# Second block: the memory's key-value projection moved from behind the token projection to in front of it

## Chip, core and metric

One Trainium2 chip, one of its NeuronCores. The metric is the device time of one execution in microseconds (us). Before the change it is 3353.66 us (median of 3 runs, 3353.45 to 3354.75).

## What is computed

A two-layer first block (mixer and MLP) produces 512 tokens of width 1024. A second block of two layers follows. Its first layer projects the normed tokens by `a_w_in_2`, and beside them 256 rows of a memory, which depend on no token, by `mem_w_kv_2`:

```python
h = rms_norm_2(x, a_norm[l])
proj = h @ a_w_in[l]
q, k, v, qm, gate = jnp.split(proj, [...], axis=-1)
...
kvm = rms_norm_2(mem, mem_norm[l]) @ mem_w_kv[l]
km, vm = jnp.split(kvm, 2, axis=-1)
```

Queries and keys of both are normed per head and, those of the tokens, rotated; attention, a SiLU gate and an output projection follow.

## The kernel before

Tokens and memory lie in tiles of 128 rows: tiles 0 to 3 are tokens, 4 and 5 are the memory. A product in float32 is made of three matmuls in the rounded type: each operand is split into a rounded part ("hi") and the rest ("lo"), and hi·hi, hi·lo and lo·hi are summed in PSUM.

**Weights** come through a ring of two slots. A list of streams (L3545 on) fixes their order, and `gemm` (L319) works through one stream: SP issues the load of slot s as soon as the matmuls that last read s are done, and at the end of a stream it issues the two first loads of the next one (`first_loads`, L310). A weight in the ring is split in four pieces. `project2` (L2365) has VectorE do both halves of that, a cast (L400) and a subtraction (L404). Only the first slot behind the MLP is different (`given=True`): ScalarE rounds it (L2134) and GpSimd subtracts (L2224) as parts of the MLP's own program, in front of token tile 1's remainder on GpSimd.

**The MLP's end** (`mlp`, L1924). VectorE adds the last outputs to each token tile and norms it twice, tile after tile. ScalarE scales the tile (L2147), TensorE turns it (L725), ScalarE places it with the gains (L750) and rounds it (L743), GpSimd makes the remainder (L758). The memory's two tiles went through this in the middle of the MLP's last products. TensorE is in `last_turn` (L2357) by then: 20 filler transposes (L716), and the turn of the last token tile (3) behind group 0 of the token projection. ScalarE's program places and rounds tile 3 ahead of any evacuation of the projection.

**The second block's entry** (`second_block`, L3354) then has these stages on TensorE, in this order:

1. Token projection: 8 slots of 320 columns, 4 groups (token tiles) of 24 matmuls each, into `P2`. Group results go through 4 PSUM banks; a group waits for the evacuation (ScalarE, L2392) of the group four before it.
2. Memory projection: 2 slots of 256 columns, 2 groups of 24 matmuls each, into `MK[0]`.
3. Gates (`normed_heads`, L3509, and `features`, L2398): 2 slots of 512 columns, 8 groups of 24 matmuls, 512 wide. ScalarE rounds the first slot (L3534) behind the last evacuation of the projection in front of it; GpSimd subtracts its pieces (L404), and rounds and subtracts the second slot.
4. Attention, whose TensorE part waits for the heads to be normed.

VectorE, beside that: head norms of the token queries and keys inside the last token slots; when the tokens are evacuated, `gained` (L2480, two products of 3072 columns) and `turned` (L953 to L958, the rotation); then, when the memory is evacuated as well, the norms of the memory heads and query heads (L2460 to L2480). Every one of those products reads two operands in SBUF.

Of the kernel before, what the change touches and what calls it, by code (L numbers as in the profile page):

```python
# [20 lines left out]
D = 1024  # L21
KD = D // P
S, M = 512, 256
T = S + M
XT, CT, NT = S // P, M // P, T // P
# [6 lines left out]
KV_COLS = 256 + ROT + 2 * KVH * HD  # L32
# [76 lines left out]
def build(nc, A, out):  # L109
    ctx = ExitStack()  # L110
    with ctx:
# [15 lines left out]
        def signal(name):  # L127
            return Signal(ctx.enter_context(nc.semaphore(name)))
# [23 lines left out]
        def view(at, *shape):  # L152
            n = int(np.prod(shape))
            v = U[:, at:at + n]
            if len(shape) == 2:
                return v.rearrange("p (a b) -> p a b", b=shape[1])
            if len(shape) == 3:
                return v.rearrange("p (a b c) -> p a b c", b=shape[1], c=shape[2])
            return v
# [30 lines left out]
        evac_done = signal("evac_done")  # L190
# [13 lines left out]
        ht_ready = signal("ht_ready")  # L204
# [59 lines left out]
        def stream(n, parts, issue):  # L264

            streams.append((n, parts, issue))
# [4 lines left out]
        def slot(s, k, n, at=0):  # L271
            return ring[s][:, at:at + k * n].rearrange("p (k n) -> p k n", n=n)

        def columns(w, k, width, base=0):
            def issue(sp, s, load):
                return [sp.dma_start(slot(s, k, width), rows(w, k)[:, :, ds(load * width + base, width)])]
            return issue
# [440 lines left out]
        def turn_tile(pe, p, n, xn, bank, warm=0):  # L718

            if n >= 2:  # L720
                pe.wait_ge(turn_taken.sem, p.taken + n - 1)
            keep_warm(pe, bank, warm)
            pe.wait_ge(xn_ready.sem, p.xn + n + 1)
            for k in range(KD):
                last = pe.transpose(ps[:, bank + k // 4, k % 4 * P:(k % 4 + 1) * P], xn[:, k * P:(k + 1) * P], ident[:, :])  # L725
            last.then_inc(turn_done.sem, 1)
# [1197 lines left out]
        def mlp(l, nq, mix, wo_done_at):  # L1924
# [24 lines left out]
            more = l + 1 < DEPTH  # L1949
# [5 lines left out]
            gained = tile_gained.n  # L1955

            next_hi = (PROJECT_W if more else A_W)[0]
            next_n = KD * (KV_COLS // 2 if more else 320)

            def next_piece(q):  # L1960
                return slice(q * next_n // 4, (q + 1) * next_n // 4)
# [300 lines left out]
        P2 = view(0, XT, 2560)  # L2262
        MK = [X[:, XT:NT, 0:512], view(18432, CT, 512)]
# [87 lines left out]
        A_W = [rounded_view(f"a_w_hi{s}", "U", 21504 + s * 4096, 4096) for s in range(SLOTS)]  # L2351
# [5 lines left out]
        def last_turn(pe, g, at, xn):  # L2357

            if g == 0:
                pe.wait_ge(z_taken.sem, z_taken.n)  # L2360
                keep_warm(pe, 4, 20)
            if g == at:
                turn_tile(pe, now, NT - 1, xn, 2)

        def project2(tiles, width, src, dst, w_hi=None, join=True, ready=None, bank=0, behind=None, beside=None,  # L2365
                     gain=None, by=("vector", "vector"), between=None, given=False):

            n0 = len(tiles)  # L2370

            def mms(s, g, d):
                t = tiles[g]
                tokens = slice(t * P, (t + 1) * P)
                if w_hi:
                    pairs = [p for k in range(KD) for p in parts(part_of(src[0], k, tokens), part_of(src[1], k, tokens),
                                                                *weight_parts(s, w_hi, width, k, 0, width))]
                else:
                    pairs = [(src[:, k, tokens], slot(s, KD, width)[:, k, :]) for k in range(KD)]
                return [(bank + d, width, pairs)]  # L2380

            def evac(b, n):
                @b.scalar
                def _(act):
                    def body(i):
                        for s in range(2):
                            for g in range(n0):
                                d = s * n0 + g
                                if beside:
                                    beside(act, i * 2 + s, g)  # L2390
                                act.wait_ge(mm_done.sem, i * (2 * n0) + mm_done.n + d + 1)
                                act.activation(dst[:, g, ds(i * (2 * width) + s * width, width)],  # L2392
                                               ps[:, bank + d % 4, 0:width], ACT.Copy).then_inc(evac_done.sem, 1)
                    loop(n, body)
            gemm(n0, mms, evac, 4, (by, KD * width, w_hi, 4, (gain, gain)) if w_hi else None, join, ready, behind=behind,
                 between=between, given=given)
# [956 lines left out]

        def second_block():  # L3354
            def ready(pe, g):
                last_turn(pe, g, 1, view(32448, D))
                pe.wait_ge(ht_ready.sem, now.ht + CT + g + 1)

            split_ht2 = HT_HI, HT_LO
            qk = heads(P2[:, :, 0:2 * DIFF_W])  # L3360
            differential = HeadNorms([(qk[:, :, 0:12], gains64[:, 0, :]), (qk[:, :, 12:24], gains64[:, 1, :])],
                                     [qk[:, :, 0:12], qk[:, :, 12:24]])
            taken = evac_done.n

            def behind(dve, slot_index):

                if slot_index == 5:
                    dve.wait_ge(evac_done.sem, taken + 5 * XT)
                    differential.squares(dve, [0])
                elif slot_index == 6:  # L3370
                    differential.squares(dve, [1])
                    differential.means(dve)
                elif slot_index == 7:
                    differential.normed(dve)

            def beside(act, slot_index, g):
                if slot_index == 6 and g == 2:
                    differential.root(act)
            project2(range(XT), 320, split_ht2, P2, A_W, False, ready, 4, behind, beside, given=True)
            project2(range(XT, NT), 256, split_ht2, MK[0], A_W, False, None, 4)  # L3380
            nc.vector.wait_ge(evac_done.sem, evac_done.n - 2 * CT)
            differential.gained(nc.vector)
            differential.turned(nc.vector)
            constants_load(0)
            normed_heads(4, split_ht2, GT[0], A_W, [(heads(P2[:, :, 3 * DIFF_W:]), gains64[:, 2, :]),
                                                    (heads(MK[0][:, :, 0:MEM_W]), gains64[:, 3, :])])
            entry = softmaxes(0, P2[:, :, 3 * DIFF_W:], Out(0))

            values_and_entry(entry)
            split_b = B_HI, B_LO  # L3390
            def mem_placed(pe, g):
                if g in (0, 2):
                    pe.wait_ge(turn_taken.sem, entry.p.taken + XT + 1 + g // 2)

            def banks_free(pe, g):
                if g == 0:
                    pe.wait_ge(evac_done.sem, evac_done.n)
            features(3, split_b, K6, ACT.Copy, B_W, hi=K6H, lo=K6L, gain=2, join=False, ready=mem_placed)
            memory_and_queries(split_b, entry)
            norms = HeadNorms([(heads(QM2), gains64[:, 4, :]), (heads(MK[1][:, :, 0:MEM_W]), gains64[:, 5, :])], [])  # L3400
            made = evac_done.n

            def behind(dve, slot_index):
                if slot_index == 0:
                    dve.wait_ge(evac_done.sem, made)
                    norms.squares(dve, range(2))
                    norms.means(dve)
                    norms.normed(dve)
                    norms.gained(dve)
                    dve.sem_inc(heads_normed.sem, 1)  # L3410

            def beside(act, g):
                if g == 1:
                    norms.root(act)
            heads_normed.n += 1
            features(3, split_b, Q6, ACT.Copy, B_W, beside=beside, hi=Q6H, lo=Q6L, scale=HD ** -0.5, gain=3, join=False,
                     behind=behind)
            constants_load(1)
            features(4, split_b, GT[1], ACT.Silu, B_W, join=False, gain=3, ready=banks_free)
            out = Out(1)  # L3420
            softmaxes(1, QM2, out)
            sticks(out)
# [119 lines left out]
            stream(8, 6, gates_issue(l))  # L3542


        stream(8, 1, columns(A["a_w_in_2"][0], KD, 320))  # L3545
        stream(2, 1, columns(A["mem_w_kv_2"][0], KD, 256))
        stream(2, 1, columns(A["a_w_in_2"][0], KD, 512, A_IN - D))
        stream(2, 1, columns(A["a_w_out_2"][0], KD, 512))
        def memory_issue(sp, s, load):
# [11 lines left out]
        now = first_ht()  # L3561
        for l in range(DEPTH):
# [17 lines left out]
            now = mlp(l, nq, mix, wo_done_at)  # L3580
# [52 lines left out]
```

## Time and profile before

| | |
|---|---|
| median of 3 runs | 3353.66 us |
| the profiled execution, its time | 3359.32 us |
| its span | 3357.5 us |
| TensorE clock granted, mean | 0.98 |
| busy share of the span | TensorE 93%, VectorE 61%, ScalarE 31%, GpSimd 30% |
| matmuls of `gemm` (L374) on the chain that ended last | 14% of the span |

Times in the trace count from the span's start. "PE" is TensorE, "DVE" VectorE, "ACT" ScalarE, "POOL" GpSimd. A row's first two numbers are its start and its length in us; in brackets stands the idle time in front of it and what ended that. The matmuls' lengths overlap, since they are pipelined, so their pace is read from start to start.

### The profile page before, as it was taken

Reading aid. Unit: us, or ns where it says so; the run is one execution under the profiler, and the core shown is the slowest. Engines: PE = TensorE matmul, PEld = TensorE weight load, DVE = VectorE, ACT = ScalarE, POOL = GpSimd, SP = SyncE. Lnnn points to the kernel's source line nnn. Section 1 sums busy time; section 2 is a strip of 40 time slices with the busy share of each in tenths; the row PEclk is TensorE's granted clock in tenths of the full one; section 3 lists DMA queues with packets and bytes.
Section 4 is the critical chain, followed back from the end, with each engine's and each line's share of the span. In section 5 each row is a group of like instructions: output and inputs, shape, how many; then the busy total and the mean of one; then the engine's idle time right before and its main releaser. Section 6 shows DMA issues by size and latency. Waiting matters only on the chain.

```text
span 3357.5 us, 39973 instructions
## 1 busy us (share of the span) xinstructions
PE 3126.6 (93%) x16104; PEld 2542.7 (76%) x16104; DVE 2042.5 (61%) x3016; ACT 1031.4 (31%) x1807; POOL 1022.2 (30%) x762
## 2 busy tenths in 40 slices
PE   7999989999999999999899998899999997899898
PEld 4986767888488888889676675588879876787676
DVE  4576876555665555582687554666665856667454
ACT  3135773000231112141367201322222136421352
POOL 1003776552210000020088575200002225521262
PEclk9999999999999999999999999999999999999899
DMA  6411003333222121214101566132212310122100
GB/s 207 159 53 29 11 29 101 107 107 111 112 76 76 51 76 51 76 43 160 29 1 38 148 169 202 51 117 101 101 51 94 110 51 1 51 76 99 43 1 26
DMA packets 206360, 267.87 MB, mean 80 GB/s; under 512 B 29296, under 2 KB 133696, under 8 KB 205536
## 3 DMA queue, kind: packets, MB, share of 16 engines
q1 hardware_dynamic: 204096, 265.30, 24.5%
q8 instruction: 128, 2.10, 0.3%
q14 instruction: 56, 0.46, 0.0%
q10 hardware_dynamic: 2080, 0.01, 0.0%
HBM read 254.65 MB, written 10.52 MB: 79 GB/s over the span
## 4 chain that ended last, share of the span: by engine, by line
PE 39%; DVE 6%; POOL 2%; ACT 2%; issue 2%; DMA 1%; SPq 0%; DVEq 0%; POOLq 0%; ACTq 0%
PE ps L374 14%; PE ps L2025 5%; PE ps L2035 4%; PE ps L2538 2%; PE ps L1337 2%; PE ps L1801 2%; PE ps L1320 1%; PE ps L716 1%; PE ps L1290 1%; PE ps L1102 1%; PE ps L2869 1%; PE ps L3225 1%; POOL p_lo L3071 1%; PE ps L3177 0%; DVE w_lo L404 0%
## 5 line engine op out<-in xcount | busy, mean ns | idle before, releaser
L758 POOL TENSOR_TENSOR ht_lo<-HT,ht_hi 128x1024 fp32r<-128x1024 f32 x28 | 69.1, 2471 | 1050.3 <-DVE X L711 611.8
L2025 PE MATMUL ps<-ht_hi,w_hi 128*128 128x512 f32 (+1 forms) x832 | 286.5, 344 | 18.5 <-POOL ht_lo L758 9.8
L2025 PE MATMUL ps<-ht_lo,w_hi 128*128 128x512 f32 (+1 forms) x832 | 285.3, 343 | 0.0
L2025 PE MATMUL ps<-ht_hi,w_lo 128*128 128x512 f32 (+1 forms) x832 | 285.3, 343 | 0.0
L2035 PE MATMUL ps<-w_hi,a_hi 128*128 128x512 f32 x640 | 252.1, 394 | 4.3 <-DVE a_lo L2160 4.3
L2035 PE MATMUL ps<-w_lo,a_hi 128*128 128x512 f32 x640 | 250.9, 392 | 0.0
L2035 PE MATMUL ps<-w_hi,a_lo 128*128 128x512 f32 x640 | 250.5, 391 | 0.0
L374 PE MATMUL ps<-w_lo,ht_hi 128*128 128x320 f32 (+2 forms) x800 | 244.1, 305 | 0.0
L1505 POOL TENSOR_TENSOR p_lo<-ring,p_hi 128x512 fp32r<-128x512 f32 x156 | 200.4, 1297 | 89.5 <-DVE p_hi L1460 67.2
L596 DVE SCALAR_TENSOR_TENSOR U<-U,stat 128x512 f32<-128x512 f32 x224 | 219.4, 980 | 12.8 <-DMA U<-w_ada_dram 2.6
L374 PE MATMUL ps<-gate_ht_hi,gate_w_hi 128*128 128x512 f32 (+1 forms) x576 | 212.6, 369 | 12.4 <-POOL w_lo L1687 6.7
L374 PE MATMUL ps<-ht_lo,gate_w_hi 128*128 128x512 f32 (+1 forms) x576 | 205.3, 356 | 0.0
L374 PE MATMUL ps<-gate_ht_hi,w_lo 128*128 128x512 f32 (+1 forms) x576 | 205.1, 356 | 0.0
L2085 ACT ACTIVATE U<-ps 128x512 f32<-128x512 f32 (+1 forms) x104 | 51.6, 498 | 478.8 <-PE ps L2025 471.2
L1669 ACT ACTIVATE U<-ps,bgate 128x512 f32<-128x512 f32 (+1 forms) x72 | 44.5, 618 | 472.8 <-PE ps L374 379.3
L2025 PEld LDWEIGHTS ps<-ht_hi,w_hi 128*128 128x128 f32 x832 | 160.4, 193 | 37.8 <-POOL ht_lo L758 10.2
L2158 DVE TENSOR_TENSOR U<-U 128x512 f32<-128x512 f32 (+1 forms) x104 | 67.0, 644 | 179.3 <-ACT U L2085 178.5
L2025 PEld LDWEIGHTS ps<-ht_lo,w_hi 128*128 128x128 f32 x832 | 160.3, 193 | 17.9 <-issue 0.2
L2025 PEld LDWEIGHTS ps<-ht_hi,w_lo 128*128 128x128 f32 x832 | 160.2, 193 | 17.5
L2173 DVE TENSOR_TENSOR ring<-ps,U 128x512 f32<-128x512 f32 x140 | 96.4, 688 | 120.1 <-PE ps L2035 120.1
L374 PE MATMUL ps<-project_w_hi,ht_hi 128*128 128x320 f32 (+1 forms) x512 | 156.7, 306 | 8.5 <-DVE w_lo L404 6.5
L1448 DVE TENSOR_REDUCE U<-ps 128x1 f32<-128x768 f32 (+1 forms) x144 | 133.0, 923 | 38.5 <-PE ps L1290 35.4
(433 smaller groups left out, 8395.3 us busy)
## 6 DMA issues: line engine op xcount, KB each, us to landing
ring<-w_dram SPq DMA_DIRECT2D x30, 2048.0 KB, 7.7
U<-w_ada_dram SPq DMA_DIRECT2D x80, 512.0 KB, 3.7
ring<-w_in_dram SPq DMA_DIRECT2D x48, 512.0 KB, 6.5
ring<-w_in_dram SPq DMA_DIRECT2D x8, 1280.0 KB, 5.8
ring<-a_w_in_dram SPq DMA_DIRECT2D x8, 1280.0 KB, 6.5
ring<-w_ada_dram SPq DMA_DIRECT2D x4, 2048.0 KB, 10.8
hi_scratch<-ht_hi SPq DMA_DIRECT2D x2, 3072.0 KB, 8.8
gate_ht_hi<-hi_scratch SPq DMA_DIRECT2D x8, 768.0 KB, 4.4
```

The lines of the kernel that those rows point to most:

```text
L374: last = pe.matmul(ps[0:lhsT.shape[1], bank, 0:cols], lhsT, rhs, start=(k == 0), stop=(k == len(pairs) - 1))
L596: ins = dve.scalar_tensor_tensor(acc, w, by, acc, ALU.mult, ALU.add)
L758: pool.tensor_tensor(HT_LO[:, :, tokens], HT[:, :, tokens], HT_HI[:, :, tokens].bitcast(F32), ALU.subtract).then_inc(ht_ready.sem, 1)
L1337: last = pe.matmul(o, lhsT[:, t, :], rhs[:, c], start=(n == 0 and t in (0, XT) and t == (XT if j == 6 else 0)), stop=(n == 2 and t == NT - 1))
L1448: dve.tensor_reduce(dst, src, AX_X, ALU.max, negate=True).then_inc(m_taken.sem, 1)
L1505: pool.tensor_tensor(PL[g % PB][:, :], PF[g % PB], PH[g % PB][:, :].bitcast(F32), ALU.subtract).then_inc(p_split.sem, 1)
L1801: last = pe.matmul(ps[:, wo_bank(l, t) + h, :], MIX[:, k, t * P:(t + 1) * P], w[:, k, :], start=(k == 0), stop=(k == KD - 1))
L2025: last = pe.matmul(ps[:, g % 4, 0:c1 - c0], lhsT, rhs, start=(k + j == 0), stop=(k == KD - 1 and j == 2))
L2035: last = pe.matmul(ps[:, 4 + z % 4, :], lhsT, rhs, start=(start and j == 0), stop=(stop and j == len(pairs) - 1))
L2158: dve_chain.link(dve, dve.tensor_tensor(r, r, r, ALU.mult))
L2173: dve_chain.link(dve, dve.tensor_tensor(PROD[h], ps[:, 4 + z % 4, :], G_ROWS[:, 0 if t < XT else 1, h * 512:(h + 1) * 512], ALU.mult))
L2538: last = pe.matmul(ps[:, i * XT + t, :], lhsT, rhs, start=(k == self.order[0] and n == 0), stop=(k == self.order[-1] and n == 2))
```

## The change

The memory's stream and its projection go in front of the tokens'. What the MLP's end splits for the next stage is now the memory's first slot (256 columns instead of 320). The memory projection takes the MLP's `given` slot; the token projection has its first slot split by VectorE like the others. The turn of token tile 3 goes to the start of the token projection, behind the memory projection on TensorE. VectorE waits for all evacuations, the tokens' now the last.

```diff
-            next_n = KD * (KV_COLS // 2 if more else 320)
+            next_n = KD * (KV_COLS // 2 if more else 256)
...
             def ready(pe, g):
-                last_turn(pe, g, 1, view(32448, D))
+                if g == 0:
+                    turn_tile(pe, now, NT - 1, view(32448, D), 2)
                 pe.wait_ge(ht_ready.sem, now.ht + CT + g + 1)
+
+            def mem_ready(pe, g):
+                last_turn(pe, g, None, None)
+                pe.wait_ge(ht_ready.sem, now.ht + g + 1)
...
+            project2(range(XT, NT), 256, split_ht2, MK[0], A_W, False, mem_ready, 4, given=True)
             taken = evac_done.n
...
-            project2(range(XT), 320, split_ht2, P2, A_W, False, ready, 4, behind, beside, given=True)
-            project2(range(XT, NT), 256, split_ht2, MK[0], A_W, False, None, 4)
-            nc.vector.wait_ge(evac_done.sem, evac_done.n - 2 * CT)
+            project2(range(XT), 320, split_ht2, P2, A_W, False, ready, 4, behind, beside)
+            nc.vector.wait_ge(evac_done.sem, evac_done.n)
             differential.gained(nc.vector)
             differential.turned(nc.vector)
...
+        stream(2, 1, columns(A["mem_w_kv_2"][0], KD, 256))
         stream(8, 1, columns(A["a_w_in_2"][0], KD, 320))
-        stream(2, 1, columns(A["mem_w_kv_2"][0], KD, 256))
```

## Rows read from the trace of the kernel before

**Rows 1.** The page: the chain that ended last, shares by engine.

```profile
PE 39%; DVE 6%; POOL 2%; ACT 2%; issue 2%; DMA 1%; SPq 0%; DVEq 0%; POOLq 0%; ACTq 0%
```

**Rows 2.** That chain in order of time, around the entry: start, us, what.

```profile
2528.98 1.04 ACT ht_hi L743
...
2530.72 1.86 POOL w_lo L2224
...
2536.79 3.49 PE ps L374 x12
...
2541.40 109.13 PE ps L374 x744
2650.55 5.55 DMA ring<-mem_w_kv_dram
...
2665.89 11.41 POOL w_lo L404 x4
...
2677.33 39.73 PE ps L374 x174
```

**Rows 3.** Timeline of TensorE: fillers, turn of tile 3, first and last matmuls.

```profile
2527.23 4.70 PE L716 MATMUL ps<-ident 128*128 128x128 f32 x40 [0.47 <-DVE X L2175]
...
2540.07 1.33 PE L725 MATMUL ps<-ident,U 128*128 128x128 f32 x8
2541.16 0.39 PE L374 MATMUL ps<-a_w_hi,ht_hi 128*128 128x320 f32 x1
...
2650.36 0.28 PE L374 MATMUL ps<-a_w_hi,ht_hi 128*128 128x256 f32 x1
...
2655.99 0.28 PE L374 MATMUL ps<-a_w_hi,ht_lo 128*128 128x256 f32 x1
...
2664.10 0.28 PE L374 MATMUL ps<-a_w_hi,ht_lo 128*128 128x256 f32 x1
```

**Rows 4.** Busy time by stretches; the granted TensorE clock stands behind POOL.

```profile
2532.00:2537.00 5.00, 2.47 (x13) 1.98 (x14) 4.49 (x10) 3.67 (x11) 5.00 (x4) 1.00 0.00 0
2537.00:2541.00 4.00, 4.00 (x18) 3.65 (x18) 3.93 (x4) 1.21 (x2) 4.00 (x3) 0.57 0.01 4
...
2669.40:2674.00 4.60, 4.51 (x11) 3.46 (x12) 4.60 (x3) 0.48 (x1) 4.60 (x2) 0.52 0.60 224
```

**Rows 5.** GpSimd's line L2224: count, then ns, minimum/median/maximum.

```profile
L2224 POOL TENSOR_TENSOR w_lo<-ring,project_w_hi x4: 1339/1620/2319, 1491.4 to 1496.8; 128x544 fp32r<-128x544 f32 x4
L2224 POOL TENSOR_TENSOR w_lo<-ring,a_w_hi x4: 1552/1784/2518, 2530.7 to 2536.7; 128x640 fp32r<-128x640 f32 x4
```

**Rows 6.** Timeline of ScalarE: placing and rounding tile 3, last evacuation of the memory.

```profile
2541.44 2.18 ACT L750 ACTIVATE HT<-ps,gains 128x128 f32<-128x128 f32 x8 [2.95 <-PE ps L725]
2543.65 1.06 ACT L743 ACTIVATE ht_hi<-HT 128x1024 fp32r<-128x1024 f32 x1
...
2664.41 0.38 ACT L2392 ACTIVATE X<-ps 128x256 f32<-128x256 f32 x1 [2.49 <-PE ps L374]
```

**Rows 7.** Timeline of VectorE, one instruction a row.

```profile
2531.37 2.44 DVE L711 SCALAR_TENSOR_TENSOR X<-X,stat,U 128x1024 f32<-128x1024 f32 x1
...
2656.12 0.43 DVE L400 CAST a_w_hi<-ring 128x512 fp32r<-128x512 f32 x1 [9.11 <-DMA ring<-mem_w_kv_dram]
2656.59 0.69 DVE L404 TENSOR_TENSOR w_lo<-ring,a_w_hi 128x512 fp32r<-128x512 f32 x1
...
2663.78 3.36 DVE L2480 TENSOR_TENSOR U<-U,rope 128x3072 f32<-128x3072 f32 x1
...
2667.17 2.59 DVE L953 TENSOR_TENSOR U<-U,modc 128x384 f32<-128x384 f32 x1
...
2706.34 0.69 DVE L2480 TENSOR_TENSOR X<-X,rope 128x512 f32<-128x512 f32 x1
```

**Rows 8.** GpSimd's line L404 in the gates: ns, minimum/median/maximum, first and last start.

```profile
L404 POOL TENSOR_TENSOR w_lo<-ring,a_w_hi x8: 2592/2634/3460, 2665.9 to 2694.0; 128x1024 fp32r<-128x1024 f32 x8
```

**Rows 9.** DMA issues of the entry: KB each, median us from issue to landing.

```profile
ring<-a_w_in_dram SPq DMA_DIRECT2D x8, 1280.0 KB, 6.5
```

## The prediction

> **What bounds the kernel now.** I read the page first: the chain that ended last is TensorE more than all others together [rows 1], so an edit is worth what it does to TensorE's waits. Then the chain in order of time around the second block's entry [rows 2]: the tokens' matmuls run without a break from 2541.40 for 109.13 us; in front of them TensorE waits for GpSimd's pieces of the first weight slot (2530.72 on), behind them for a load (5.55), for ScalarE's rounding and GpSimd's four pieces of the gate weights (11.41); from 2677.33 it is the bound again. So three waits stand around the two projections, and the question is which of them the new order removes. TensorE's timeline gives the pace [rows 3]: 31 token groups from 2541.16 to 2650.36, or 3.52 us each; the memory's first slot takes 5.75 (2650.36 to 2656.11, 0.12 a matmul), and its last matmul starts at 2664.10. The memory stage takes 13.9 us for 11.5 of matmuls: moving it can save no more than its place does.
>
> The sum is made against the profiled execution (3359.32 us, span 3357.5), 5.7 us above the median of 3353.66; I carry the difference over to the median.
>
> **1. Memory slot 0 in front.** What releases it is not its load but the queue: ScalarE rounds behind tile 1's L743 (2528.98), GpSimd starts at 2530.72 [rows 2]. That stays. Only the pieces are shorter, 512 columns for 640: a piece of 544 takes 1.34 undisturbed [rows 5], so I estimate 1.27. VectorE's L711 (2.44 [rows 7]) runs against the first, as before. I put the last piece at 2536.8; in the old order TensorE went on with the third at 2536.79 [rows 2], and the last began at 2536.7 and ended, 1.55 later, near 2538.2 [rows 5]. Bounds: 2535.7 (four times 1.27 from 2530.6) and 2538.2. TensorE has 30 matmuls left then. Between 2532 and 2537 it was busy half the time, and the granted clock then fell to 0.57, near the lower level (1.2 of 2.4 GHz) until 2541 [rows 4]; I expect the same. Slot 0 ends at 2542.4, between 2540.4 (0.12 each) and 2544 (twice that).
>
> **2. Memory slot 1.** VectorE splits it when the MLP's norms leave it free, near 2537. Cast and subtraction of a piece take 0.43 and 0.69 [rows 7], but GpSimd makes the remainders of tiles 1 and 2 meanwhile. I put the four pieces at 2540.0, 2543.1, 2544.2 and 2545.3; the second group then runs free and the memory ends at 2549.0. Bounds: 2546.2 (5.75 behind 2540.4) and 2550.5.
>
> **3. The turn of tile 3 and its queue.** It cost TensorE about 1.1 us between two groups (2540.07 to 2541.16 [rows 3]), and ScalarE's placing, rounding and evacuation were covered by tokens. Now the turn is behind the memory on TensorE, while the memory's evacuations are behind tile 3 on ScalarE, and token group 0 wants the first of them for its bank. So TensorE waits for turn 1.1, placing 2.2, rounding 1.1, evacuation 0.4 [rows 6]: tokens start at 2553.8. The first token slot's load is issued when memory slot 0 is done (2542.4) and lands 6.5 later [rows 9], its first piece at about 2550.2: covered by that queue with 3.6 us to spare. If the queue were not there, the tokens would start at 2550.2. The second slot lands near 2555.5, needed only at 2568. GpSimd's remainder of tile 3 is needed by group 3, ten us in: free.
>
> **4. The tokens.** 32 groups of 3.52 are 112.6: last matmul at 2666.4. TensorE idles some 3.7 us before them. After the idle stretch in front of the gates the clock was 0.52 from 2669.4 to 2674 [rows 4]; behind this one I add 1.5, between 0 and 2. So the projections end at 2667.9 instead of 2664.2, or **+3.7** (ends: memory done at 2546.2 and no clock loss, -0.6; done at 2550.5 and 2 lost, +5.7). The waits for the memory's load are gone, but the one at the front is longer.
>
> **5. The gates.** The load of their first slot now has a whole token slot to land. That is worth nothing: ScalarE's rounding stands behind the last evacuation (2664.41 plus 0.38 [rows 6]) in either order, with GpSimd (2665.89 [rows 2]) 1.1 us later. But VectorE's products are elsewhere now. `gained` used to run during the memory's second slot and end at 2667.14; its tail lay 1.24 us over GpSimd's first piece, which took 3.46 for a usual 2.63 [rows 7, 8]. And VectorE's next product, only 384 columns, took 2.59 and L711 2.44 [rows 7]: each waited for GpSimd's piece. So a product of two SBUF operands and a GpSimd piece exclude each other, but for some 0.4 us at a piece's start (1.24 less 0.83). Now both products (3.36 each) start with the evacuation's end, 1.1 us ahead of GpSimd. Piece 1 loses 3.36 - 1.1 - 0.4 = 1.9; the second product slips in between pieces and piece 2 loses 3.36 - 0.4 = 3.0. Before it was 0.83, so the fourth piece is **4.0** later, and TensorE's first gate group with it. Bounds: 0 (GpSimd is not held) and 6.7 (both products in full). Some 0.4 for a clock that stays low longer: **+4.4**.
>
> The Trainium skill, page "SBUF — State Buffer", section "Who interferes with whom", says that an operation of VectorE with two SBUF inputs and a GpSimd operation that reads SBUF lock each other out for the whole instruction, the first issued winning. By that rule the first piece of before should have lost the whole overlap of 1.24 where the row has 0.83, and the sum for the gates would be 4.4 instead of 4.0.
>
> **6. Behind the gates.** VectorE's chain (two products, rotation, head norms) ended at 2707.0, 42 us behind the evacuation [rows 7]; with the second product ending 9.0 behind it instead of 2.3 it takes some 49. The gates then last 52 + 4.4, so about 8 us of cover are left for attention's wait on the normed heads. ScalarE's one square root there holds back evacuations of gate groups that no later group needs. Fewer or different instructions there are none: matmuls, loads and evacuations are the same in number.
>
> **Sum:** 3.7 + 4.4 = +8.1 us, so 3361.8.
>
> **Rivals.**
> - *The projections' wait alone.* GpSimd gets its pieces in, or TensorE's first gate group is bound elsewhere. Then +3.7: 3357.4. For it: in the old trace the rotation's short products cost GpSimd's pieces next to nothing (median 2.634, minimum 2.592 [rows 8]). Against: the 3.46 there came from this very product. Chance 0.24.
> - *The clock stays low.* The two broken starts (memory, gates) each leave TensorE at the lower clock for one stretch more, as the 4.6 us at 0.52 [rows 4]: some 2 us each, +12.1: 3365.8. Chance 0.11.
> - *The other side: the memory fills the idle end of the MLP.* TensorE runs fillers from 2527.23 for 4.70 us [rows 3], and the memory's tiles are ready well before. If it were done by 2537.6 (3.52 ahead of token group 1), the whole 13.9 would go: with the gates' +4.4 about -9.5, 3344.2. It decides at GpSimd's first piece: 11.5 of matmuls must begin at 2526, so that piece some 6 us ahead of 2530.72. Against: both ScalarE's rounding and GpSimd's pieces stand where they stood in programs that run in order. Chance 0.11.
> - That the order of stages is not the one written can't be: each engine's program is in order.
>
> **The numbers.** Forecast 0.54; rivals 0.24, 0.11, 0.11. What a measurement of this kernel can tell from no change is about 0.2%, or 6.7 us; +8.1 is above that by little, its own spread (+5 to +11) crosses it. Slower by over 0.2%: most of the forecast (0.46) and the clock rival, 0.57. Within: the rest of the forecast, the first rival, and a little of the last, 0.32. Faster 0.11. The range leaves out the faster rival and the far upper tail: 3353 to 3367, from both terms at their low ends (-0.6 and 0) to +13.3, near both at their high ones.
>
> **What would show it.** In the changed profile: GpSimd's first L2224 piece still near 2530.7; a gap on TensorE of 3 to 4 us behind the turn of tile 3, ended by ScalarE's L2392; tokens from about 2554 at 3.52 a group; GpSimd's first two L404 pieces of the gates at 4.5 and 5.6 us; the gates' last six-matmul burst some 16.5 us behind the last evacuation instead of 12.5. Wrong, if the tokens start before 2548, if that gap is ended by VectorE's pieces, or if the two L404 pieces stay at 2.6.

## The result, and the profile after

The changed kernel takes 3364.85 us (median of 10 runs, 3361.34 to 3371.45) where the kernel before took 3355.12 beside it (10 runs): ratio **1.0026 [1.0018, 1.0035]**. A second series gave 1.0035 [1.0022, 1.0047]. It is slower by some 10 us; 3361.8 was forecast, in a range of 3353 to 3367. Of the 3.0 us between 3361.8 and 3364.85, 1.5 are the base: the kernel before had 3353.66 when the forecast was made and 3355.12 beside the changed one.

The profiled executions (span 3357.5 before, 3360.8 after) differ by less, because they also differ where nothing was changed: in the new one GpSimd's first piece of the entry begins at 2524.04 us instead of 2530.72. ScalarE's rounding of tile 1, which stands ahead of that piece and is the same in both kernels, is as much earlier (before: 2528.98 [rows 2]):

```profile
2522.41 1.04 ACT L743 ACTIVATE ht_hi<-HT 128x1024 fp32r<-128x1024 f32 x1
```

In a second profile of the changed kernel the piece begins at 2528.73, and over all the profiles here between 2524.0 and 2531.1, so this is how executions differ and not the change. All times below count from that start, **P**. **E** is the end of the last evacuation of the two projections, and the stage ends where ScalarE starts the last gate evacuation.

| us | before | after | forecast (a sign marks a difference) |
|---|---|---|---|
| P to first token matmul (the memory then done, in the new order) | | 23.47 | 23.1 |
| P to E | 134.07 | 139.23 | +3.7 |
| E to the end of GpSimd's fourth gate piece | 12.49 | 16.36 | +4.0 |
| E to the last gate evacuation | 52.30 | 57.54 | +4.4 |
| P to the last gate evacuation | 186.37 | 196.77 | +8.1 |

The chain that ended last, in order of time, in the changed kernel [rows 2]: start, us, what.

```profile
2530.90 2.75 DVE w_lo L404
...
2533.66 2.55 DVE a_w_hi L400
...
2542.97 0.87 PE ps L725 x8
2543.84 3.67 issue
2547.51 115.30 PE ps L374 x768
...
2664.35 12.65 POOL w_lo L404 x3
...
2677.04 43.75 PE ps L374 x180
```

The 5.55 us for the memory's load is gone from the chain, as the change makes one expect. In its place stand 3.67 us between the turn of tile 3 and the tokens, tokens that take 115.30 where 32 groups of 3.52 are 112.6, and a longer wait for GpSimd in front of the gates. TensorE's timeline of the same kernel shows the gaps [rows 3]:

```profile
2542.80 1.03 PE L725 MATMUL ps<-ident,U 128*128 128x128 f32 x8
2547.51 0.61 PE L374 MATMUL ps<-a_w_hi,ht_hi 128*128 128x320 f32 x1 [3.67 <-issue]
...
2669.07 0.77 PE L374 MATMUL ps<-ht_hi,a_w_hi 128*128 128x512 f32 x1 [6.28 <-POOL w_lo L404]
...
2674.39 0.51 PE L374 MATMUL ps<-ht_hi,a_w_hi 128*128 128x512 f32 x1 [2.42 <-POOL w_lo L404]
...
2677.04 0.80 PE L374 MATMUL ps<-ht_hi,a_w_hi 128*128 128x512 f32 x1 [0.81 <-POOL w_lo L404]
```

"issue" says that no releaser was recognised. ScalarE's timeline names it [rows 6]: tile 3 is placed and rounded, then the memory's evacuations follow, and the tokens start when the first of them is through.

```profile
2543.88 2.17 ACT L750 ACTIVATE HT<-ps,gains 128x128 f32<-128x128 f32 x8 [12.23 <-PE ps L725]
2546.08 1.06 ACT L743 ACTIVATE ht_hi<-HT 128x1024 fp32r<-128x1024 f32 x1
2547.05 1.19 ACT L2392 ACTIVATE X<-ps 128x256 f32<-128x256 f32 x4
2553.71 0.44 ACT L2392 ACTIVATE U<-ps 128x320 f32<-128x320 f32 x1 [5.48 <-PE ps L374]
```

The last line is the first token group's evacuation, 6.20 us behind that group's first matmul (2547.51 to 2553.71). At full clock, in the kernels with fillers below, the same stretch takes 3.80, so 2.40 us were lost. The stretches show why [rows 4]; the granted clock is the third number from the end.

```profile
2543.90:2547.50 3.60, 0.00 (x0) 0.02 (x1) 2.98 (x5) 3.57 (x11) 0.28 (x1) 0.79 0.97 274
2547.50:2550.00 2.50, 2.49 (x9) 2.50 (x10) 0.88 (x2) 0.73 (x3) 2.09 (x1) 0.50 0.36 130
2550.00:2553.30 3.30, 3.30 (x15) 3.30 (x15) 3.23 (x6) 0.00 (x0) 0.00 (x0) 0.57 0.00 0
2553.30:2556.00 2.70, 2.70 (x20) 2.70 (x19) 1.25 (x3) 0.44 (x1) 0.00 (x0) 1.00 0.03 6
...
2669.00:2674.30 5.30, 2.90 (x6) 1.83 (x6) 5.26 (x2) 0.00 (x0) 5.30 (x1) 0.69 0.29 105
...
2677.00:2682.40 5.40, 5.36 (x12) 3.98 (x13) 5.37 (x4) 0.00 (x0) 5.32 (x3) 0.50 0.01 3
```

TensorE stood idle for 3.67 us and then ran at the lower level, 1.2 GHz, for most of its first group; it was full again from 2553.3 (1.00). The same happened once more behind the gaps of the gates, until 2682.4 (0.50).

At the gates VectorE's and GpSimd's rows are to be laid side by side. VectorE, the two products of `gained` and the end of its chain [rows 7]:

```profile
2663.37 3.36 DVE L2480 TENSOR_TENSOR U<-U,rope 128x3072 f32<-128x3072 f32 x1 [8.43 <-ACT U L2392]
2666.76 5.38 DVE L2480 TENSOR_TENSOR U<-U,rope 128x3072 f32<-128x3072 f32 x1
...
2709.15 0.69 DVE L2480 TENSOR_TENSOR X<-X,rope 128x512 f32<-128x512 f32 x1
2720.81 1.42 DVE L3037 TENSOR_SCALAR k_lo<-cst 1x512 fp32r<-1x512 f32 x4 [10.97 <-PE ps L374]
```

GpSimd, the pieces of the entry and those of the first gate slot [rows 5, 8]:

```profile
2524.04 6.54 POOL L2224 TENSOR_TENSOR w_lo<-ring,a_w_hi 128x512 fp32r<-128x512 f32 x4 [7.19 <-ACT a_w_hi L2134]
...
2664.35 4.57 POOL L404 TENSOR_TENSOR w_lo<-ring,a_w_hi 128x1024 fp32r<-128x1024 f32 x1 [114.76 <-ACT a_w_hi L3539]
2668.89 5.45 POOL L404 TENSOR_TENSOR w_lo<-ring,a_w_hi 128x1024 fp32r<-128x1024 f32 x1
2674.30 2.69 POOL L404 TENSOR_TENSOR w_lo<-ring,a_w_hi 128x1024 fp32r<-128x1024 f32 x1
2676.95 2.68 POOL L404 TENSOR_TENSOR w_lo<-ring,a_w_hi 128x1024 fp32r<-128x1024 f32 x1
```

The two engines take turns. Product 1 ends at 2666.73 and piece 1 2.19 us later, at 2668.92; product 2, begun at 2666.76, gets on only then and ends 3.22 later, at 2672.14; piece 2 ends 2.20 behind that. A piece alone takes 2.6, a product alone 3.36, so some 0.4 us at the start of a piece are not held up. Behind the gates VectorE still has cover: its chain is done at 2709.84 and waits 10.97 us for TensorE.

### The profile page after: what moved, and what is told of

Read it like the earlier page. It is cut to its first block, busy times and chain, and to the rows that moved or that the text cites. A ratio compares the mean times of both kernels' runs of the same rounds, so it can differ in the third digit from the quotient of the medians.

```text
span 3360.8 us, 39974 instructions
## 1 busy us (share of the span) xinstructions
PE 3127.6 (93%) x16104; PEld 2542.3 (76%) x16104; DVE 2039.5 (61%) x3016; ACT 1030.2 (31%) x1807; POOL 1025.1 (31%) x762
## 4 chain that ended last, share of the span: by engine, by line
PE 39%; DVE 6%; POOL 2%; ACT 2%; issue 2%; DMA 1%; SPq 0%; DVEq 0%; POOLq 0%; ACTq 0%
PE ps L374 14%; PE ps L2025 5%; PE ps L2035 4%; PE ps L2538 2%; PE ps L1337 2%; PE ps L1801 1%; PE ps L1320 1%; PE ps L716 1%; PE ps L1290 1%; PE ps L1102 1%; PE ps L2869 1%; PE ps L3225 1%; POOL p_lo L3071 1%; DVE w_lo L404 0%; PE ps L3177 0%
```

## The experiments

Each kernel was timed beside the one before, in 10 or 11 runs; 56 fillers, 28 fillers (both times) and the second series of the changed kernel in 5 or 6. "Stage" is the time from P to the last gate evacuation in the profiled execution (before: 186.37).

| kernel | P to E | E to last gate | stage | ratio to before |
|---|---|---|---|---|
| after | 139.23 | 57.54 | 196.77 | 1.0026 [1.0018, 1.0035] |
| after, second series | 140.46 | 56.17 | 196.63 | 1.0035 [1.0022, 1.0047] |
| turn of tile 3 early | 134.58 | 56.49 | 191.07 | 1.0012 [1.0003, 1.0021] |
| `gained` early | 139.24 | 51.56 | 190.80 | 1.0014 [1.0005, 1.0023] |
| both | 134.58 | 51.58 | 186.16 | 1.0002 [0.9993, 1.0011] |
| before, with the new wait alone | 133.95 | 57.47 | 191.42 | 1.0019 [1.0010, 1.0027] |
| `gained` in eight products | 139.22 | 52.36 | 191.58 | 1.0013 [1.0004, 1.0022] |
| 56 fillers | 139.17 | 57.57 | 196.74 | 1.0030 [1.0018, 1.0042] |
| 28 fillers | 136.83 | 56.20 | 193.03 | 1.0034 [1.0021, 1.0046] |
| 28 fillers, second series | 136.81 | 56.19 | 193.00 | 1.0036 [1.0023, 1.0049] |
| 28 fillers and `gained` early | 136.84 | 51.58 | 188.42 | 1.0004 [0.9994, 1.0014] |
| both, first gate slot rounded early | 134.66 | 47.93 | 182.59 | 0.9990 [0.9981, 0.9999] |
| the same, `gained` in eight products | 134.61 | 46.98 | 181.59 | 0.9987 [0.9978, 0.9996] |

### The turn of tile 3 back inside the memory projection

```diff
 def ready(pe, g):
-    if g == 0:
-        turn_tile(pe, now, NT - 1, view(32448, D), 2)
     pe.wait_ge(ht_ready.sem, now.ht + CT + g + 1)
 def mem_ready(pe, g):
-    last_turn(pe, g, None, None)
+    last_turn(pe, g, 1, view(32448, D))
```

> Edit to the changed kernel: the turn of tile 3 goes back to the memory projection's group 1 of slot 0, so that placing and rounding it lie beside the memory's second slot; nothing else. Theory (ScalarE's queue behind the turn holds the tokens): the wait of 3.67 us behind the memory goes; the tokens then start when VectorE has the first piece of their slot 0, about 20.5 us behind GpSimd's first L2224 piece instead of 23.5, group 0 follows the pieces, and the broken clock is met less: token projection's last evacuation 4 to 5 us earlier against that piece, the time some 3356.5 if the changed kernel is 3361. Rival (load and split of the first token slot hold the tokens anyway): less than 1 us is gained and the gap ends with VectorE's L404.

P to E fell by 4.65 us and the time with it. The gap in front of the tokens is gone, and with it the low clock (1.00 from 2548.3 on, where the tokens begin). P to E is still 0.5 over before, and the timelines of VectorE and of TensorE in this kernel say where:

```profile
2536.94 2.63 DVE L400 CAST a_w_hi<-ring 128x512 fp32r<-128x512 f32 x1
2539.60 0.69 DVE L404 TENSOR_TENSOR w_lo<-ring,a_w_hi 128x512 fp32r<-128x512 f32 x1
2540.21 2.58 DVE L400 CAST a_w_hi<-ring 128x512 fp32r<-128x512 f32 x1
```

```profile
2543.57 0.39 PE L374 MATMUL ps<-a_w_hi,ht_hi 128*128 128x256 f32 x1 [2.25 <-DVE w_lo L404]
```

The memory's second slot is split while GpSimd makes the remainders of tiles 1 to 3, and two casts of 0.42 take 2.6 each. In the kernel before GpSimd was idle beside that slot.

### `gained` ahead of the last evacuation

```diff
 elif slot_index == 7:
     differential.normed(dve)
+    differential.gained(dve)
 ...
-differential.gained(nc.vector)
 differential.turned(nc.vector)
```

> Edit to the changed kernel: the two products of gained (L2480) run inside the last token slot, behind the norms, where VectorE is idle for 8.4 us; nothing else. Theory (each product locks GpSimd's piece out): GpSimd's four L404 pieces of the gates take 2.63 each, the fourth ends about 11.7 us behind the last evacuation instead of 16.4, the gates end 52 us behind it instead of 57.5, the whole is 5 us less. Rival (the gates are longer because TensorE comes to them from another stage, or because of the loads): pieces and gates stay within 1 us of the changed kernel.

The gates took 51.56 instead of 57.54. GpSimd's source row for them in this kernel:

```profile
L404 POOL TENSOR_TENSOR w_lo<-ring,a_w_hi x8: 2584/2686/2735, 2669.1 to 2696.6; 128x1024 fp32r<-128x1024 f32 x8
```

No piece is longer than 2.74 us. VectorE is busy beside them here as well, with the rotation; but its products have 384 columns (0.55 us alone), little more than the 0.4 us at a piece's start that are not held up.

### The new wait in the old order

```diff
-nc.vector.wait_ge(evac_done.sem, evac_done.n - 2 * CT)
+nc.vector.wait_ge(evac_done.sem, evac_done.n)
```

> Edit to the kernel before: VectorE waits for the memory's evacuations too ahead of gained (one line); the order of the projections stays the old one. Theory (the products' place alone makes the gates longer): GpSimd's first two pieces take about 4.5 and 5.5 us, the gates end some 57 us behind the last evacuation instead of 52.3, the time is 4 to 5 us above before, 0.13%. Rival (the term belongs to the new order as a whole): the gates stay at 52 us and the time is that of before.

This is the kernel before, memory last, and only `gained` starts late. The gates lose 5.17 us (57.47), as much as in the changed kernel (5.24), with the same longest piece in GpSimd's source row:

```profile
L404 POOL TENSOR_TENSOR w_lo<-ring,a_w_hi x8: 2587/2640/5452, 2662.8 to 2694.7; 128x1024 fp32r<-128x1024 f32 x8
```

The time is 1.0019 of before, 6 to 7 us where 4 to 5 were expected. So half of the stage's loss comes from one wait, and the order of the projections has no part in it but that it asks for that wait.

### Short products: is it the length of one, or the work?

```diff
-differential.gained(nc.vector)
+for src, g in differential.groups:
+    for t in range(XT):
+        dve_chain.link(nc.vector, nc.vector.tensor_tensor(
+            src[:, t:t + 1], src[:, t:t + 1], bc(bc(g, 1, src.shape[2]), 1, 1), ALU.mult))
```

> The changed kernel with `gained` cut from two products of 3072 columns into eight of 768; the same work, in the same place. Theory (GpSimd and VectorE take turns, a whole instruction each: a gate piece waits for the end of the product that it meets, so what counts is the length of one product): no piece waits longer than one product of about 0.9 us, so the four pieces take about 12.1 us in place of 15.28, the longest about 3.5 us in place of 5.45, the fourth ends at about E + 13 in place of E + 16.4, and the last gate evacuation starts at about E + 54.3 in place of E + 57.5; the whole about 3 us under the changed kernel, ratio to the kernel before about 1.0017. Rival (the pieces are slowed by the share of time in which VectorE works on SBUF, however it is cut): four pieces 15 us again, E + 57.5, ratio 1.0026.

The same work in the same place, and the gates take 52.36. GpSimd's timeline has the four pieces, its source row the longest:

```profile
2666.14 11.47 POOL L404 TENSOR_TENSOR w_lo<-ring,a_w_hi 128x1024 fp32r<-128x1024 f32 x4 [114.75 <-ACT a_w_hi L3542]
```

```profile
L404 POOL TENSOR_TENSOR w_lo<-ring,a_w_hi x8: 2346/2992/3085, 2666.1 to 2696.0; 128x1024 fp32r<-128x1024 f32 x8
```

Theory said 12.1 for the four and 3.5 for the longest; they are 11.47 and 3.09. It had left out the 0.4 us: a piece of 2.6 beside a product of 0.96 then takes 3.2. The rival (a share of time, however it is cut) would have left 15 us and is out. It is VectorE that pays: the first seven short products lasted 18.91 us, the first of them alone (0.96) and each of the next six behind an operation of GpSimd (2.5 to 3.2), and that is covered.

### Fillers in the gap in front of the tokens

```diff
 if g == 0:
     turn_tile(pe, now, NT - 1, view(32448, D), 2)
+    pe.wait_ge(turn_taken.sem, now.taken + NT - 1)
+    keep_warm(pe, 0, 28)
```

> Edit to the changed kernel: 28 filler transposes (some 3.3 us at 0.117 each) on TensorE behind the turn of tile 3, in the gap before the tokens; nothing else. Theory (the gap drops the clock and token group 0 pays for it): the clock is at its upper level from the first token matmul, group 0 takes 3.5 us instead of 6.2, the token stage ends 2.5 us earlier against GpSimd's first L2224 piece. Rival (group 0 is slow because its pieces or evacuations come late): no change, group 0 stays at about 6 us.

This missed: P to E stayed at 139.17. TensorE's timeline shows two things at once.

```profile
2545.60 1.04 PE L725 MATMUL ps<-ident,U 128*128 128x128 f32 x8
2546.47 6.42 PE L716 MATMUL ps<-ident 128*128 128x128 f32 x56
2552.64 0.39 PE L374 MATMUL ps<-a_w_hi,ht_hi 128*128 128x320 f32 x1
```

The 28 fillers are 56 products in the trace (as the MLP's 20 are 40 in [rows 3]), 0.11 us each at full clock, and end at 2552.89; tile 3 had been rounded at 2549.94. The first token group then ran at full clock (2552.64 to an evacuation at 2556.44, or 3.80), but the tokens started 2.34 us later behind P (25.81 for 23.47), so what the clock gave was lost in waiting for the fillers. With `keep_warm(pe, 0, 14)` there are 28:

> The changed kernel with fillers in the 3.7 us that TensorE has no work between the memory and the tokens, 28 products in place of the 56 of the earlier try. Those ran from 2546.47 to 2552.89, while tile 3 had been rounded at 2549.94: the clock stayed full (group 0 of the tokens at 0.146 us per matmul), but the tokens started 2.7 us late, which is as much as the clock had cost. Theory (the granted clock of 0.50 to 0.57 behind the gap costs 2.7 us): 28 products end at about the time at which tile 3 is rounded, the tokens start 3.7 us behind the turn as in the changed kernel and run at full clock; E - P about 136.6 in place of 139.23, ratio about 1.0018. Rival (the slow first group is not the clock's: waits for the weights or for the rounding behind it): group 0 takes 6.2 us again, E - P 139.2 or more, ratio 1.0026.

```profile
2546.28 1.04 PE L725 MATMUL ps<-ident,U 128*128 128x128 f32 x8
2547.16 3.29 PE L716 MATMUL ps<-ident 128*128 128x128 f32 x28
2550.99 0.38 PE L374 MATMUL ps<-a_w_hi,ht_hi 128*128 128x320 f32 x1 [0.55 <-issue]
```

The tokens start 0.55 us behind the fillers, the first group is evacuated 3.80 us behind its first matmul (ScalarE's timeline), and its stretch is at full clock:

```profile
2554.79 0.44 ACT L2392 ACTIVATE U<-ps 128x320 f32<-128x320 f32 x1 [3.07 <-PE ps L374]
```

```profile
2547.20:2550.99 3.79, 3.25 (x30) 3.08 (x29) 3.28 (x5) 3.60 (x11) 0.29 (x1) 1.00 0.89 263
2550.99:2554.50 3.51, 3.51 (x24) 3.51 (x25) 1.82 (x3) 0.73 (x3) 2.12 (x1) 1.00 0.27 94
```

P to E is 136.83, or 2.40 under the changed kernel: all that the first group had lost. (The 136.4 in the expectations of the next kernels with fillers counts to the start of the last evacuation, 0.44 ahead of E, so the gain in hand is 2.4, not 2.84.) But the five times did not follow: 1.0034. So the changed kernel and this one were timed once more, side by side.

> The changed kernel as it is, beside the fillers of the same call, so that both stand against the same runs of the kernel before: ratio 1.0026 again, E - P 139.2, last gate evacuation at E + 57.5.

> The 28 filler products again, beside the changed kernel. Their profile showed group 0 of the tokens at full clock and E - P 136.39, 2.84 under the changed kernel, but the five times had a ratio of 1.0034 [1.0021, 1.0046], above the changed kernel's 1.0026. Theory (the clock's 2.7 us are won on the path, and the five times were high by chance or by something ahead of the stage): ratio 0.0008 under that of the changed kernel in the same call, about 1.0018. Rival (fillers cost elsewhere what they win here): E - P 136.4 again, and a ratio at or above that of the changed kernel.

Again P to E is 136.81, and again the time shows nothing: 1.0036 beside 1.0035. That fits the rival. Its other half, that the loss then stands somewhere else, was tried where the gates are short, with `gained` early and the same fillers:

> The kernel with `gained` in the last token slot (ratio 1.0014 [1.0005, 1.0023], from P to the last gate evacuation 190.80 us, before 186.37), and the 28 filler products between the memory and the tokens, which took E - P to 136.4 in two profiles while the ratios (1.0034 and 1.0036) showed nothing of it. Theory (the fillers win 2.8 us on the path and those ratios lie at the edge of what runs scatter): E - P 136.4, gates 51.5, together 187.9; ratio about 1.0005, between 0.9995 and 1.0014. Rival (the fillers cost outside the stage as much as they win in it, or more): the same 187.9 in the stage, and a ratio of 1.0014 or more.

P to E is 136.84 and the gates take 51.58. The ratio is 1.0004 against 1.0014 without fillers, but the two intervals overlap, and the medians say nothing of it: 4.06 us above those of before here, 4.29 without fillers. The intervals are 0.002 wide or more, the gain sought is 0.0008. In the stage the 2.4 us stand in three profiles; that they arrive in the whole time is not shown, and the rival stays open.

One source of scatter can be named: behind the last gate evacuation, where these kernels hold the same work, their profiled executions took 634.4 us (`gained` in eight products) to 646.9 (28 fillers and `gained` early); the kernel before took 640.4, the last one in the table 634.8. The traces part at several places there. One of them is the lock again: some 265 us behind that evacuation a cast of VectorE (128x768, 0.56 us alone) takes 2.60 where it meets an operation of GpSimd, in all the profiles but the two with eight products, where it takes 0.56. That is 2 us of the 6; the rest was not traced.

### Both repairs, and what the new order then allows

> The changed kernel with both repairs: the turn of tile 3 back in the memory projection, and `gained` in the last token slot, ahead of E. Theory (the two losses are separate and are all of it): E - P about 134.6 as with the early turn alone, last gate evacuation E + 51.5 as with the early `gained` alone, together 186.1 us from P in place of 196.8, against 186.4 in the kernel before: ratio 0.9985 to 1.0005. Rival (they share a part, or a third loss is left behind the gates): the two gains don't add, ratio 1.001 or more.

The gains add: 186.16 us in the stage, 186.37 before, ratio 1.0002 [0.9993, 1.0011]. The two losses are the whole of it, within what these times and profiles tell. The new order then gives nothing, until something uses it: the slot ahead of the gates now lasts 14 us, so the gate weights land 6 to 7 us ahead of E, and ScalarE can round them there. In the old order SP issued their load at 2656.30, and such a load takes 8.0, so it landed some 0.5 us ahead of E by this estimate; early rounding was not run there.

```diff
 def beside(act, slot_index, g):
     ...
+    if slot_index == 7 and g == 2:
+        gates_rounded(act, 4, A_W, 16 * 4)
```

`gates_rounded` holds the wait for the load and the four roundings that `normed_heads` has behind the last evacuation; they are taken out there.

> As the kernel with both repairs, and ScalarE rounds the first gate slot ahead of the evacuation of group 2 of the last token slot, as soon as its weights have landed (8 us behind the end of slot 6, so about E - 6), so that GpSimd's four pieces start at about E - 5 in place of E + 1. This order makes it possible: with the tokens last, the slot in front of the gates lasts 14 us, with the memory last it was 5.6 us. Theory: the fourth piece ends at about E + 6.5, TensorE starts the gates within 0.5 us of E, clock full, and waits some 2 us in group 0 for the pieces; last gate evacuation at about E + 46.5, E - P 134.6, together about 181 us from P: 5 us under the kernel before, ratio 0.9984. Rival (VectorE's norms of the memory and query heads then set the start of the attention, or GpSimd's second gate slot does): the last gate evacuation comes at E + 46.5 to E + 50, and the time behind it grows by what is won; ratio 0.9990 to 1.0000.

The gates took 47.93, 1.4 more than expected, and the time fell under that of before by little (0.9990, with an interval that ends at 0.9999). The step that was missed is the lock of this very study. GpSimd's pieces now start at 2655.74 and run into `gained`, which stands in that slot (VectorE and GpSimd):

```profile
2652.97 8.85 DVE L2480 TENSOR_TENSOR U<-U,rope 128x3072 f32<-128x3072 f32 x2
```

```profile
2655.74 13.58 POOL L404 TENSOR_TENSOR w_lo<-ring,a_w_hi 128x1024 fp32r<-128x1024 f32 x4 [114.07 <-ACT a_w_hi L3518]
```

One piece took 5.46. With `gained` cut in eight there:

> As the kernel that rounds the first gate slot early, with `gained` in the last token slot cut into eight products of 768 columns. There the four pieces took 13.58 us because one of them met the long products (5.46 us, twice a piece alone), and ended at E + 8.5; TensorE waited 1.96 and 0.42 us for them. Theory (turns of whole instructions): with products of 0.9 us the pieces take about 11.6 us as they did with the short products behind E (11.47), and end at E + 6.6; the last gate evacuation comes at about E + 46.6 in place of E + 48.4, the ratio to the kernel before is about 0.9985. Rival (the pieces take 13.6 us again): E + 48.4, ratio 0.999.

The four products that met GpSimd's pieces took 3.0 us each (0.96 alone), the pieces 3.1. The stage is 181.59 us, 4.8 under before, with the last gate evacuation at E + 46.98 (by the count of the expectation, from the start of the last evacuation, 47.4); the time is 3349.61 us beside 3355.97, ratio **0.9987 [0.9978, 0.9996]**: under both kernels. How much of it is the stage the times don't show: in the profiled execution another 5.7 us are gone behind the last gate evacuation (634.8 for 640.4), and the 11 times fall into two groups, 3349.2 to 3349.6 and 3352.5 to 3354.6. The pieces took 12.28, not 11.6, and ended at E + 7.1, so TensorE still waits for them, at full clock (TensorE's timeline):

```profile
2666.78 0.50 PE L374 MATMUL ps<-ht_hi,a_w_hi 128*128 128x512 f32 x1 [0.19 <-POOL w_lo L404]
2669.82 0.50 PE L374 MATMUL ps<-ht_hi,a_w_hi 128*128 128x512 f32 x1 [1.39 <-POOL w_lo L404]
2672.86 0.50 PE L374 MATMUL ps<-ht_hi,a_w_hi 128*128 128x512 f32 x1 [1.38 <-POOL w_lo L404]
```

## Why the prediction was right, step by step

The sign, the two places and the mechanism at each were as predicted; the sum of +8.1 was 2.3 short of the stage's +10.4. Of the 2.3, 0.9 and 1.0 are the clock behind the two gaps, and 0.4 is a later start of the tokens.

1. **Memory slot 0.** Its end was put at 11.7 us behind P; it came at 11.27. ScalarE's and GpSimd's queue sets it, and that did not move. The clock fell behind the pieces as before, but less far (0.74 from 2530.3 to 2534.3, forecast 0.57).
2. **Memory slot 1.** The end of the memory was put at P + 18.3; the turn behind it starts at P + 18.76. VectorE's pieces ran into GpSimd's remainders as foreseen (2.75 for one of 0.69 in the chain above), and so did a cast (2.55).
3. **The queue behind the turn.** Forecast: turn, placing 2.2, rounding 1.1, evacuation 0.4, tokens at P + 23.1. Measured: 2.17, 1.06 and P + 23.47. The load was covered, as said: VectorE had split the whole first token slot by 2546.95. The early turn shows the price of the queue net: 3.67 of the gap and 2.40 of the clock are gone, 1.1 come back in the memory's second slot (a wait of 2.25 at its third piece, where the changed kernel waits 0.98 at its second) and 0.3 in the first token group, which leaves the 4.65.
4. **The clock at the tokens.** This is the first term that was mis-sized: 1.5 (0 to 2) forecast, 2.40 measured (6.20 against 3.80 for the group), outside its bounds. The row that it was taken from [rows 4] says as much by itself: 4.6 us at a clock of 0.52 are 2.2 us lost, and the forecast took less than its own row. Here it was 5.8 us at 0.50 and 0.57. The fillers give all of the 2.40 back on the path.
5. **The gates' pieces.** Forecast 4.5 and 5.6 us, fourth piece 4.0 later; measured 4.57, 5.45 and 3.87. The late `gained` alone does that (57.47 in the old order), and short products undo it. The Trainium skill, page "SBUF — State Buffer", section "Who interferes with whom", has the two engines shut each other out for the whole instruction. By that the delay should have been 4.4; the trace has 3.87, nearer the 4.0 that left 0.4 us of a piece's start unheld. The same section says that which one goes on is decided by who issued first, and the turns above (product, piece, product, piece) agree.
6. **The clock at the gates.** The second term that was mis-sized, in this profile: 0.4 forecast. From the fourth piece's end to the last gate evacuation it is 39.81 us before and 41.18 after, so 1.37. It is not fixed. With the same four pieces it is 39.82 in the second profile of the same kernel and 39.83 in both with 28 fillers, 40.13 with the early turn, 41.17 with the late `gained` in the old order and 41.20 with 56 fillers: a loss of 0 to 1.4, with the 0.4 inside.
7. **Behind the gates.** VectorE's chain was put at E + 49 with 8 us of cover; it ended at E + 46.6, with 10.97.

Of the rivals, "the projections' wait alone" falls with the gates' pieces, and "the memory fills the idle end of the MLP" because GpSimd's first piece stands where it stood in the program, and the memory could not begin ahead of it. "The clock stays low" asked for +12.1, some 2 us at each of two starts. Its mechanism is there (2.40 and 1.37, of which the forecast had 1.5 and 0.4), which puts the stage, at 10.4, between forecast and rival.

The prediction gives its signs as times of the old trace, and read so, two of them speak against it in the first profile: the tokens start at 2547.51, ahead of the 2548 that it called wrong, and GpSimd's first piece stands 6.7 us ahead of 2530.72, which was to be the sign of the memory filling the idle end of the MLP. Both are the shift of the whole execution. Behind P the tokens start at 23.47, where 2548 is 17.3 and the forecast of about 2554 is 23.1; and the piece follows the rounding of tile 1 by 1.63 us, before by 1.74. A sign is better given as a distance from an event that both kernels share.

## What to carry to other kernels

When a stage is moved, look at what each engine's queue puts behind it in its new place: here the load that was saved (5.55 us in the chain) was paid back by the turn of one tile placed behind the moved stage and by one wait that grew to cover it. Ahead of a piece of GpSimd that TensorE waits for, VectorE should not start long products of two SBUF operands; cut them, or put them where GpSimd is idle. A gap in front of a long run of matmuls can cost more than its length: the 3.67 us in front of the tokens cost 2.40 more in the group behind them, at 0.50 to 0.57 of the clock. Fillers in such a gap should end when the wait does: 28 products gave the 2.40 back, 56 took it again.

## What the runs showed that was not expected

- The lock reaches casts: a 128x512 cast of one SBUF operand that takes 0.42 us took 2.55 to 2.63 beside a GpSimd subtraction, in the changed kernel and with the early turn.
- Short products do not make the two engines share. In the last kernel the eight products of 768 columns lasted 16.18 us where they take 0.96 each alone: VectorE gives up the time that GpSimd keeps. It costs nothing as long as VectorE has cover.
- The low clock is not tied to a place. In the second profile of the changed kernel the entry's broken start left it at 1.00 through the first memory slot, and it fell in the second one instead, where the first profile has 1.00 from 2534.3 on; there the stretch in front of the turn, the gap and the first token group read so:

```profile
2543.00:2548.40 5.40, 5.40 (x38) 5.40 (x38) 3.23 (x7) 0.00 (x0) 0.00 (x0) 0.77 0.38 139
2549.50:2552.80 3.30, 0.00 (x0) 0.00 (x0) 1.44 (x3) 3.27 (x10) 0.00 (x1) 0.93 0.92 268
2552.80:2556.00 3.20, 2.91 (x11) 2.94 (x12) 1.28 (x2) 1.01 (x4) 2.36 (x1) 0.50 0.37 134
2556.00:2560.00 4.00, 4.00 (x19) 4.00 (x18) 3.90 (x7) 0.37 (x1) 0.00 (x0) 0.60 0.00 0
```

The 3.67 us gap and the low group behind it are there again, P to E is 1.2 longer, and the gates lose nothing to the clock. A term for the clock needs bounds as wide as what the rows show it to do, here 0 to 2.7 us at a broken start.
